# First feed-forward run chunk by chunk over four feature blocks, with the norms of chunks 1 to 3 between its steps

## The edit

The first four feature blocks (two weight units) of group 0 are run chunk by chunk in every feed-forward: all four blocks of chunk 0, then of chunk 1, and so on; both units are then in use until the last of these sixteen steps. The list of weight units has the two ahead of the modulation units that followed them. In the very first feed-forward only chunk 0 is normed ahead; the norms of chunks 1, 2 and 3 stand at steps 2, 6 and 10 in the queues of TensorE, ScalarE and VectorE. The load of x chunk 1 waits for the third modulation unit's product (before: the second's), and chunks 2 and 3 for the chunk before to arrive (before: for the third and fourth modulation product).

```diff
+def up_blocks(g):
+
+    pus = list(range(GROUPS[g][1] // 2))
+    return [pus[:2]] + [[pu] for pu in pus[2:]] if g == 0 else [[pu] for pu in pus]
+
+def up_order(g, pus):
+
+    if len(pus) == 2:
+        return [(pu, cc, t) for t in range(NT) for pu in pus for cc in range(2)]
+    return [(pu, cc, t) for pu in pus for cc in range(2) for t in range(NT)]
+
+UP_ALL = [(GROUPS[g][0] + 2 * pu + cc, t) for g in range(len(GROUPS)) for pus in up_blocks(g) for pu, cc, t in up_order(g, pus)]
+UP_NO = {ft: n for n, ft in enumerate(UP_ALL)}
+
+FIRST_NORM = {4 * t - 2: t for t in range(1, NT)}
...
-            for pu in range(gn // 2):
-                c0 = (g0 + 2 * pu) * 128
-                wgu = gu[l * 2 + f]
-                units.append((("gu", l, f, g, pu),
-                              [(wgu[:, :, c0:c0 + 256], 0, KD, 256),
-                               (wgu[:, :, DFF + c0:DFF + c0 + 256], KD * 256, KD, 256)],
-                              "up_mm", (l, f, g0 + 2 * pu + 1, NT - 1)))
-                mods(("pu", l, f, g, pu))
+            for pus in up_blocks(g):
+                for pu in pus:
+                    c0 = (g0 + 2 * pu) * 128
+                    wgu = gu[l * 2 + f]
+                    units.append((("gu", l, f, g, pu),
+                                  [(wgu[:, :, c0:c0 + 256], 0, KD, 256),
+                                   (wgu[:, :, DFF + c0:DFF + c0 + 256], KD * 256, KD, 256)],
+                                  "up_mm", (l, f, g0 + 2 * pu + 1, NT - 1)))
+                for pu in pus:
+                    mods(("pu", l, f, g, pu))
...
-            for t in range(1, NT):
-                norm_sum(0, 0, t)
...
-                for pu in range(gn // 2):
-                    unit = ("gu", l, f, g, pu)
-                    wait_unit(unit)
-                    wg, wu = wview(unit, 0, KD, 256), wview(unit, KD * 256, KD, 256)
-                    for cc in range(2):
+                for pus in up_blocks(g):
+                    for pu, cc, t in up_order(g, pus):
+                        unit = ("gu", l, f, g, pu)
+                        wait_unit(unit)
+                        wg, wu = wview(unit, 0, KD, 256), wview(unit, KD * 256, KD, 256)
                         fa = g0 + 2 * pu + cc
-                        for t in range(NT):
-                            r = n % 2
-                            q.wait_ge(sig["h_set"], (l, sub, t))
-                            if n >= 2:
-                                q.wait_ge(sig["silu_set"], (l, f, n - 2))
-                            for k in range(KD):
-                                ins = mm(banks[r][:], wg[:, k, cc * 128:(cc + 1) * 128], hT[:, k, cols(t)], k == 0, k == KD - 1)
-                            ins.then_inc(sig["gate_up_mm"].sem, sig["gate_up_mm"].mark((l, f, fa, t)))
-                            if n >= 2:
-                                q.wait_ge(sig["act_set"], (l, f, n - 2))
-                            for k in range(KD):
-                                ins = mm(banks[2 + r][:], wu[:, k, cc * 128:(cc + 1) * 128], hT[:, k, cols(t)], k == 0, k == KD - 1)
-                            ins.then_inc(sig["up_mm"].sem, sig["up_mm"].mark((l, f, fa, t)))
-                            n += 1
-                    pump(("pu", l, f, g, pu), 6, pumped)
-                    if PUMPS.get(("pu", l, f, g, pu)):
-                        pumped = (sig["mod_add"], PUMPS["pu", l, f, g, pu][-1])
+                        n = UP_NO[fa, t]
+                        r = n % 2
+                        q.wait_ge(sig["h_set"], (l, sub, t))
+                        if n >= 2:
+                            q.wait_ge(sig["silu_set"], (l, f, n - 2))
+                        for k in range(KD):
+                            ins = mm(banks[r][:], wg[:, k, cc * 128:(cc + 1) * 128], hT[:, k, cols(t)], k == 0, k == KD - 1)
+                        ins.then_inc(sig["gate_up_mm"].sem, sig["gate_up_mm"].mark((l, f, n)))
+                        if n >= 2:
+                            q.wait_ge(sig["act_set"], (l, f, n - 2))
+                        for k in range(KD):
+                            ins = mm(banks[2 + r][:], wu[:, k, cc * 128:(cc + 1) * 128], hT[:, k, cols(t)], k == 0, k == KD - 1)
+                        ins.then_inc(sig["up_mm"].sem, sig["up_mm"].mark((l, f, fa, t)))
+                        if (l, f) == (0, 0) and n in FIRST_NORM:
+                            norm_sum(0, 0, FIRST_NORM[n])
+                    for pu in pus:
+                        pump(("pu", l, f, g, pu), 6, pumped)
+                        if PUMPS.get(("pu", l, f, g, pu)):
+                            pumped = (sig["mod_add"], PUMPS["pu", l, f, g, pu][-1])
...
-            for n in range(KF * NT):
-                q.wait_ge(sig["gate_up_mm"], (l, f, n // NT, n % NT))
+            for n, (fa, t) in enumerate(UP_ALL):
+                if (l, f) == (0, 0) and n in FIRST_NORM:
+                    square(0, 0, FIRST_NORM[n])
+                    inv_root(0, 0, FIRST_NORM[n])
+                    shifted(0, 0, FIRST_NORM[n], range(KD))
+                q.wait_ge(sig["gate_up_mm"], (l, f, n))
...
-        norm(0, 0, range(NT))
+        square(0, 0, 0)
+        inv_root(0, 0, 0)
+        shifted(0, 0, 0, range(KD))
...
-            for t in range(NT):
-                for k in range(KD):
-                    scaled(0, 0, t, k)
+            for k in range(KD):
+                scaled(0, 0, 0, k)
...
+                        if (l, f) == (0, 0) and n in FIRST_NORM:
+                            for k in range(KD):
+                                scaled(0, 0, FIRST_NORM[n], k)
...
-            if t > 0:
-                q.wait_ge(sig["mod_mm"], (0, t))
+            if t == 1:
+                q.wait_ge(sig["mod_mm"], (0, 2))
+            elif t > 1:
+                q.wait_ge(sig[f"x_in{t - 1}"], t - 1)
```

More of the change, by code:

```diff
@@ L431, in ffn @@
             nl, nsub = NEXT[l, sub]
-            n = 0
             nd = 0
@@ L484, in down @@
                 q.wait_ge(sig["x_set"], ("n", l, f, nd - 2))
-            q.wait_ge(sig["act_set"], (l, f, (g0 + gn - 1) * NT + t))
+            q.wait_ge(sig["act_set"], (l, f, UP_NO[g0 + gn - 1, t]))
             for k in range(gn):
@@ L974, in ffn @@
             for g, (g0, gn) in enumerate(GROUPS):
-                for pu in range(gn // 2):
-                    for cc in range(2):
+                for pus in up_blocks(g):
+                    for pu, cc, t in up_order(g, pus):
                         fa = g0 + 2 * pu + cc
[L978 to L986, removed]
+                        n = UP_NO[fa, t]
+                        if (l, f) == (0, 0) and n in FIRST_NORM:
+                            for k in range(KD):
+                                scaled(0, 0, FIRST_NORM[n], k)
+                        q.wait_ge(sig["up_mm"], (l, f, fa, t))
+                        q.wait_ge(sig["silu_set"], (l, f, n))
+                        if g > 0:
+                            q.wait_ge(sig["down_mm"], (l, f, g - 1, KD - 1, t))
+                        done(h.tensor_tensor(out=actT[:, fa - g0, cols(t)], in0=banks[2 + n % 2][:], in1=sgs[n % 2][:], op=ALU.mult),
+                             "act_set", (l, f, n))
+                    for pu in pus:
+                        pump(("pu", l, f, g, pu))
                 if (l, f, g) == (0, 0, 0):
```

## The program it belongs to

```python
def sublayer_input(x, g, mod_j):
    shift, scale, gate = mod_j[:, 0], mod_j[:, 1], mod_j[:, 2]
    h = rmsnorm(x, g) * (1 + scale[:, None, :]) + shift[:, None, :]
    return h, (1 + gate)[:, None, :]

def swiglu(h, w_gu, w_down):
    g, u = jnp.split(h @ w_gu, 2, axis=-1)
    return (jax.nn.silu(g) * u) @ w_down
...
    mod = (c_act @ mod_w[layer] + mod_b[layer]).reshape(B, N_SUB, 3, D_MODEL)
    h, g = sublayer_input(x, norm_g[layer, 0], mod[:, 0])
    x = x + MACARON_W * g * swiglu(h, ffn_w_gu[layer, 0], ffn_w_down[layer, 0])
```

## Where the time went without the edit

| what | us |
|---|---|
| median of 3 runs (lowest, highest) | 3518.18 (3426.06, 3572.59) |
| profiled execution, its own time | 3425.82 |
| its span, slowest core | 3424.3 |
| TensorE busy | 2964.7 (87%) |
| VectorE busy | 1503.1 (44%) |
| ScalarE busy | 1480.5 (43%) |
| TensorE busy in the first 100 us | 25.7 |

### One profiled run, no edit

One profiled execution on the slowest core, in us unless ns is written; L12 is line 12 of the kernel. 1 busy time (PEld: TensorE's weight loads), 2 busy tenths in 40 slices (PEclk: granted clock), 3 DMA queues, 4 the chain that ended last, 5 costly groups with the idle time before them and its releaser, 6 DMA issues.

```text
span 3424.3 us, 42435 instructions; the slowest of 8 cores (3401.6 to 3424.3 us)
## 1 busy us (share of the span) xinstructions
PE 2964.7 (87%) x14452; PEld 1277.8 (37%) x14736; DVE 1503.1 (44%) x1981; ACT 1480.5 (43%) x1832; POOL 279.7 (8%) x263
## 2 busy tenths in 40 slices
PE   1999998888888888859999989999956756799997
PEld 0444443343343332214444434444422222344443
DVE  2232325556657556652313242323456776322225
ACT  4201015888898899971010151010356563411112
POOL 1010000000000000000000000000023331000000
PEclk6999999999999999979999999999988987899999
DMA  9466531132221220301413221414123224114232
GB/s 188 50 76 92 80 44 19 25 44 32 40 35 26 44 32 13 44 13 25 50 25 50 32 35 21 56 19 53 24 30 41 41 38 62 18 25 53 26 51 99
DMA packets 228062, 151.56 MB, mean 44 GB/s; under 512 B 22672, under 2 KB 218640, under 8 KB 227856
## 3 DMA queue, kind: packets, MB, share of 16 engines
q0 software_dynamic: 219184, 131.84, 29.2%
q1 hardware_dynamic: 8672, 16.99, 1.5%
HBM read 272.25 MB, written 8.39 MB: 82 GB/s over the span
## 4 chain that ended last, share of the span: by engine, by line
PE 70%; ACT 11%; DVE 8%; issue 7%; DMA 3%; POOL 0%; DVEq 0%; ACTq 0%; SPq 0%; POOLq 0%
PE bank L393 70%; ACT sp_sb L718 3%; DVE w_sb L1047 2%; DMA wslot<-mod_w 2%; ACT gelu L718 2%; DVE nrm L934 2%; DVE xT L967 1%; ACT E_sb L718 1%; ACT e_sb L718 1%; ACT hT L718 1%; DVE xc L1109 1%; ACT L718 1%; ACT ra L718 1%; ACT nrm L718 1%; DMA wslot<-ffn_w_gu 0%
## 5 line engine op out<-in xcount | busy, mean ns | idle before, releaser
L393 PE MATMUL bank<-hT,wslot 128*128 128x512 bf16 x6638 | 1515.3, 385 | 80.6 <-ACT gelu L718 26.3
L393 PEld LDWEIGHTS bank<-hT,wslot 128*128 128x128 bf16 x6784 | 661.5, 99 | 896.4 <-issue 150.0
L718 ACT ACTIVATE sg<-bank 128x512 f32<-128x512 f32 x352 | 209.7, 597 | 1446.5 <-PE bank L393 1446.5
L984 DVE TENSOR_TENSOR actT<-bank,sg 128x512 bf16<-128x512 f32 x352 | 243.1, 692 | 979.0 <-PE bank L393 967.7
L393 PE MATMUL bank<-actT,wslot 128*128 128x512 bf16 x2755 | 612.0, 379 | 8.5 <-DVE xT L967 4.6
L967 DVE SCALAR_TENSOR_TENSOR xT<-bank,gsc,xT 128x512 f32<-128x512 f32 x576 | 426.3, 748 | 366.5 <-PE bank L393 364.0
L1047 DVE TENSOR_TENSOR w_sb<-e_sb,E_sb 128x1024 bf16<-128x1024 f32 (+2 forms) x320 | 340.4, 1064 | 278.8 <-ACT E_sb L718 276.4
L393 PEld LDWEIGHTS bank<-actT,wslot 128*128 128x128 bf16 x2816 | 272.6, 98 | 341.5 <-issue 31.4
L393 PE MATMUL bank<-sp_sb,cbf 128*128 128x512 bf16 (+3 forms) x1173 | 309.3, 351 | 62.2 <-ACT sp_sb L718 34.1
L718 ACT ACTIVATE E_sb<-bank 128x1024 f32<-128x1024 f32 (+2 forms) x320 | 286.3, 895 | 65.3 <-PE bank L393 63.8
L718 ACT ACTIVATE sp_sb<-e_sb 128x1024 bf16<-128x1024 f32 (+2 forms) x320 | 295.2, 922 | 24.2 <-DVE e_sb L1036 22.3
(11 more groups left out here) (65 smaller groups left out, 1315.2 us busy)
## 6 DMA issues: line engine op xcount, KB each, us to landing
wslot<-ffn_w_gu POOLq DMA_DIRECT2D x88, 512.0 KB, 8.3
wslot<-mod_w POOLq DMA_DIRECT2D x36, 1024.0 KB, 11.0
wslot<-ffn_w_down POOLq DMA_DIRECT2D x32, 512.0 KB, 6.4
wslot<-lru_w_in POOLq DMA_DIRECT2D x20, 512.0 KB, 7.1
xT<-x SPq DMA_DIRECT2D x4, 2048.0 KB, 20.1
out<-onT SPq DMA_DIRECT2D x8, 1024.0 KB, 4.2
wslot<-ffn_w_down POOLq DMA_DIRECT2D x8, 768.0 KB, 7.0
wslot<-sb_w_qkv POOLq DMA_DIRECT2D x16, 256.0 KB, 5.0
```

What stands on the lines that cost most here:

```text
L393: return h.matmul(out, lhsT=lhsT, rhs=rhs, start=first, stop=final, skip_group_check=skip)
L718: h.activation(out=out, in_=in_, func=func, **kw).then_inc(sig[name].sem, sig[name].mark(key))
L984: done(h.tensor_tensor(out=actT[:, fa - g0, cols(t)], in0=banks[2 + n % 2][:], in1=sgs[n % 2][:], op=ALU.mult), "act_set", (l, f, n))
```

## Measured

Slower: a run takes 0.56% more time than it did.

The kernel after takes 3451.18 us (median of 20 runs, lowest 3441.46), the kernel before 3428.39 us (median of 20, lowest 3422.25). The ratio is 1.0056 with a 95% interval of 1.0041 to 1.0072: slower by 14 to 25 us. Disturbed runs are left out of every ratio, and the medians above have some in them, as had the 3518.18 us of the three first runs.

A forecast was written before the change was run, and what follows sets the result against it. The prediction took the change to act in the first 150 us, on a serial start of loads and norms. Its terms, -36 + 29 + 13 = +6 us on the profiled 3425.82 us, gave 3431 us, range 3403 to 3530 us.

The forecast's parts named there:

- The sum: Up to the first down product: -36 + 29 + 13 = +6 us.
- the price of the sixteen steps: First four blocks with four chunks, first feed-forward: about 93 us instead of 64, 29 us back.
- The first feed-forward matmul near 51 us: Start of the first feed-forward: its first matmul comes near 51 us instead of 87.42, 36 us earlier.
- The 7 us: TensorE's idle time in each of three rounds, beside about 18 us of norm on ScalarE: some 7 us.
- the 3 us a gap of the prediction: Matmuls after each idle gap in the sixteen steps: slower clock, about 3 us more per gap.
- About 10 us of wait for weights after the sixteen steps: After the sixteen steps: TensorE waits about 10 us for the next weights, and 3 us for the clock.
- Nothing won in the other three feed-forwards: Other three feed-forwards: no gain; ScalarE ends all norms before its first silu, TensorE stops at the third step either way.
- The end of the sixteen steps in the kernel before: Kernel before: 125 of 256 matmuls through at 122.1 us, the rest at 0.219 us each, done near 151 us.
- the strongest way to slower: Sixteen steps at half TensorE clock plus a 17.6 us weight wait: 3470 us; slower by over 2% had chance 0.03.

## Afterwards

### Why the prediction was wrong

The forecast was no change, 3431 us, from a sum of +6 us. The kernel became slower by 0.56% (14 to 25 us), 3451.18 us at the median. The time lies inside the range given, 3403 to 3530 us, but that says little: the range is 127 us wide, at least five times the change. Under 2% of change was given 0.95, which came true. The sum was a quarter to a half of what was measured, and the direction, called none, is clear.

In what follows a step is one feature block with one chunk, 16 matmuls; the sixteen steps are the first four blocks with the four chunks. The stage is the time up to the first matmul of the first down product.

The main cause: norming chunks 1 to 3 between the feed-forward steps puts each norm into ScalarE's queue ahead of silus that TensorE needs, and the sixteen steps then take 103.5 us where they took 63.1. With square, sum, log and exp of these three chunks left out, and with them the table loads that they need, the steps took 69.3 us and the down product came 34.8 us sooner. The second cause is the weight wait behind the steps, 14 us, which vanished when no modulation unit stood ahead of the third weight unit. The early start pays back 30.6 us of the two. One more number shows that nothing was won by the overlap: in the kernel before, the squares of chunks 1 to 3 started at 54.29, 67.06 and 80.53 us, so a norm in series took about 13 us; with the 14 us of four steps that makes 27 us, and a round of both together took 26.7 us.

The step that failed is the price of the sixteen steps, put at 29 us and measured at 40.4; it is more than half of the 20 us that the sum lacked. A wait of 5 us for weights at the start, put at nothing, comes second. Step by step, with the stage:

- The first feed-forward matmul near 51 us, 36 us earlier: chunk 0 was normed at 51.8 us and the last modulation unit came 5.9 us sooner (42.66 for 48.55), both as said. The step failed by a wait that was not in it: TensorE idled until 56.81 us for its own weights, which shared full DMA engines with x. The gain was 30.6 us.
- The sixteen steps in about 93 us instead of 64, 29 us back: the mechanism was right, the size was not. It measured 103.5 for 63.1, 40.4 us back. Idle was put at 7 us in each of three rounds; it was 8.90, 8.66 and 8.66 us, 5 us more in all. The 7 us do not follow from the prediction's own numbers: ScalarE's 18 us less two steps of 3.5 us would be 11 (it was in the norm for 17.5 us, and the rest of a step and the sum of squares ran on TensorE beside it too). TensorE's own time for the three sums of squares, 4.7 us, was in no term, and the wait of 5.12 us before the third step, for the second weight unit, was not foreseen; it stands where the kernel before had 3.93 us of idle. The slower clock at the start and after the four gaps came to about 11 us, close to the 3 us a gap of the prediction on top of the 3 us of before.
- About 10 us of wait for weights after the sixteen steps, and 3 us for the clock: it measured 4.67 + 7.58 us of idle in 14.0 us, less the 0.65 us there was before, and 2.5 us of clock. 15.9 us for 13; near.
- Nothing won in the other three feed-forwards: borne out. With only the chunk order left, the down product came at 206.2 us for 206.3 and the ratio was 1.0009 (0.9998 to 1.0020), and from 1500 us to the end TensorE waits three times for a silu in the kernel before and after, 10.5 and 10.1 us.
- The end of the sixteen steps in the kernel before, put near 151 us, is 150.5. The 125 matmuls that the prediction counted up to 122.1 us are those that the trace recorded; the kernel does 128.
- The 3470 us for the strongest way to slower have no working; a clock at half through all sixteen steps was not seen.
- The sum: +6 us forecast, +25.7 us on the slowest cores and 26.6 us in the mean of the cores. Of the 20 us missing, 5 are the start, 11 the sixteen steps, 3 the wait after them. In the time 19 us show (0.0056 of 3428.39); the rest of the kernel was 5 us shorter in the mean of that one profile, within what cores of one run differ by, and why it was is not shown.

The load order deserves its own word. From 20 to 80 us the DMA engines are full before and after (shares of 1.07 to 1.17), so a load that comes sooner makes another come later. When x chunk 1 was held back until both weight units had landed, the first step started at 52.67 us and no weight was waited for, but the square of chunk 1 started at 71.02 us instead of 64.51 and the kernel took 1.0060 of before, no better. When all norms stood ahead and the modulation units came later, the later x loads cost 4 us (stage at 210.4 us against 206.2 with the old loads).

On the clock these windows are plain, two of the kernel before and two of the kernel after (window, length, busy us with counts of TensorE, its weight loads, VectorE, ScalarE and GpSimd, then the granted clock, the DMA share and GB/s):

```profile
98.40:104.40 6.00, 5.99 (x15) 2.19 (x16) 1.26 (x2) 0.96 (x2) 0.00 (x0) 0.52 0.01 3
104.40:121.90 17.50, 17.39 (x81) 7.94 (x81) 3.46 (x5) 2.98 (x5) 0.00 (x0) 1.00 0.00 0
```

```profile
90.00:94.00 4.00, 3.92 (x10) 1.44 (x11) 1.29 (x2) 0.62 (x2) 0.00 (x0) 0.50 0.02 4
94.00:102.00 8.00, 8.00 (x38) 3.51 (x37) 1.38 (x2) 4.50 (x3) 0.00 (x0) 0.97 0.00 0
```

In the kernel before, 98.4 to 104.4 us, after 3.93 us of idle, was granted 0.52 of full speed, and from 104.4 us it was 1.00. In the kernel after, 90.0 to 94.0 us, just after 8.90 us of idle, was granted 0.50, and 94.0 to 102.0 us 0.97. The Trainium skill, "TensorE: Matmul & The Clock Gate", Part 1, "What's actually happening", says that the throttled state is the default and activity lifts it; these rows agree, 0.50 being 1.2 GHz and 1.00 being 2.4 GHz. It makes each gap dearer than its length, by 2 to 3 us here: the 48 matmuls from 90.08 us took 12.71 us, where 48 at 0.219 us are 10.5.

### What to carry to other kernels

Before work is moved from in front of a pipeline into it, write down the queue of each engine for one round. Here ScalarE had 17.5 us of norm between two silus, and TensorE could run only two steps of 3.5 us and a sum beside it; the other two steps came after it, 9.3 us with the slower clock. So a round took 26.7 us, as long as a norm and four steps one after the other in the kernel before. An early start is worth only as much as the loads allow; when the DMA is full up to that point, look at which load will be last for the new first instruction. And when two of three weight slots are held for a joint pass, the third should take the weights that follow it: one changed line in the order of the units took 14 us off the stage. In the time of the whole kernel about 6 us of them showed (ratio 1.0039 for 1.0056, with intervals that overlap).

### What the hardware showed

An idle time of 1.74 us did not lower the clock. In the kernel that leaves out square, sum, log and exp of chunks 1 to 3, the 64 matmuls behind each of two such gaps took 13.97 us, 0.218 us each, as in full flow. These are the windows of the first gap and of the stretch behind it, with the columns as above:

```profile
94.50:96.30 1.80, 0.10 (x1) 0.00 (x0) 0.40 (x1) 1.80 (x4) 0.00 (x0) 1.00 0.00 0
96.30:110.30 14.00, 13.96 (x64) 6.19 (x64) 7.92 (x12) 5.99 (x10) 0.00 (x0) 1.00 0.00 0
```

So shortening a gap of 8.7 us to 1.74 us returned more than the 7 us of it: over the sixteen steps 23.0 us of idle time and another 6.5 us in the matmuls themselves.

A switch of ScalarE's table cost 1.28 us and nothing besides where nothing else was waited for: in the kernel after, the load at 114.60 us began 0.02 us after the shift that ended at 114.58, and the silu followed 0.02 us after it. The Trainium skill, "ScalarE: Activation LUTs", "What ACT_TABLE_LOAD costs", gives about 1.28 us for the load and a drain of about 1.38 us beside it, 2.66 us in all. The load agrees; the drain does not show in these rows, and the measurement decides. A round has two such loads, 2.6 of its 26.7 us.
